# A hybrid HGRN2/mLSTM layer on 8 cores: the sample's mLSTM state products move from the chunks' two PSUM banks to the projection ring

**Profiler page.** The page is one execution under the profiler, slowest core; times in us unless marked ns, Lnnn a source line. Parts: engine busy times, 40 slices in busy tenths (PEclk is TensorE's granted clock), DMA queues, the critical chain, the costliest instruction groups (busy, mean ns, idle before and its releaser), DMA issues.

```text
span 958.0 us, 21206 instructions; the slowest of 8 cores (951.7 to 958.0 us)
## 1 busy us (share of the span) xinstructions
PE 823.8 (86%) x6699; PEld 488.0 (51%) x6699; DVE 611.9 (64%) x1299; ACT 516.9 (54%) x1008; POOL 260.6 (27%) x407
## 2 busy tenths in 40 slices
PE   1288998989899999888898899879997999799996
PEld 1234666555655656564555455545554565444442
DVE  4175577766767677764677567765776467666555
ACT  2267758585968778465456355535553455222221
POOL 2161020313141313413434304342333334201000
PEclk9989999989999999899999999999999999899998
DMA  8996433435373554524445233433353466745442
GB/s 163 225 229 116 73 48 90 97 85 111 88 163 99 122 93 111 147 72 114 112 120 125 84 100 110 121 102 85 97 129 125 87 135 144 187 154 189 141 159 104
DMA packets 80599, 116.39 MB, mean 121 GB/s; under 512 B 5554, under 2 KB 63454, under 8 KB 78832
## 3 DMA queue, kind: packets, MB, share of 16 engines
q1 hardware_dynamic: 68528, 88.29, 30.5%
q0 software_dynamic: 10816, 26.24, 17.9%
q10 hardware_dynamic: 1152, 0.52, 0.2%
HBM read 105.46 MB, written 35.81 MB: 147 GB/s over the span
## 4 chain that ended last, share of the span: by engine, by line
PE 60%; DVE 14%; issue 10%; ACT 7%; DMA 4%; POOL 3%; DVEq 0%; SPq 0%; ACTq 0%; POOLq 0%
DMA arena<-xp 4%; PE bD L2309 3%; PE bA L2309 3%; PE bC L546 3%; PE bA L546 3%; PE bB L2309 3%; PE bC L2309 3%; PE bD L1566 3%; PE bB L546 3%; PE bB L1566 2%; PE bD L546 2%; PE bA L1566 2%; DVE mixT L922 2%; PE bC L1566 2%; DVE arena L998 2%
## 5 line engine op out<-in xcount | busy, mean ns | idle before, releaser
L2003 DVE SCALAR_TENSOR_TENSOR arena<-arena,gbc,bUT 128x514 f32<-128x514 f32 x60 | 44.9, 748 | 57.5 <-PE bUT L1659 57.1
L2015 DVE SCALAR_TENSOR_TENSOR arena<-arena,gbc,bUT 128x512 f32<-128x512 f32 x64 | 47.5, 743 | 43.6 <-PE bUT L1681 43.3
L492 POOL TENSOR_TENSOR arena<-arena 64x1024 bf16<-64x1024 bf16 x8 | 15.1, 1886 | 186.4 <-DVE arena L1026 186.4
L1867 ACT ACTIVATE arena<-arena 128x256 bf16<-128x256 f32 x64 | 26.8, 418 | 69.5 <-DVE arena L2008 68.9
L1552 POOL TENSOR_TENSOR arena<-arena 128x4 f32<-128x4 f32 (+1 forms) x20 | 18.8, 941 | 131.6 <-DVE arena L2069 131.6
L1522 POOL TENSOR_TENSOR mixT<-arena 128x512 bf16<-128x512 f32 (+1 forms) x40 | 38.6, 986 | 57.5 <-DVE arena L2230 57.5
L998 DVE SCALAR_TENSOR_TENSOR arena<-arena,bUT 128x128 f32<-128x128 f32 x120 | 41.6, 347 | 17.6 <-PE bUT L596 7.1
L811 ACT ACTIVATE arena<-arena 128x128 bf16<-128x128 f32 x128 | 44.7, 396 | 10.7 <-DVE arena L998 7.9
L546 PE MATMUL bA<-hT,wbuf 128*128 128x512 bf16 (+1 forms) x200 | 44.8, 362 | 6.5 <-DVE hT L220 2.5
L546 PE MATMUL bC<-hT,wbuf 128*128 128x512 bf16 (+1 forms) x216 | 46.0, 350 | 4.0 <-DVE hT L220 1.6
L500 POOL TENSOR_TENSOR arena<-arena 128x2048 f32<-128x2048 f32 (+1 forms) x10 | 29.2, 2919 | 73.1 <-DVE arena L1048 73.1
(11 more groups left out here) (507 smaller groups left out, 2215.8 us busy)
## 6 DMA issues: line engine op xcount, KB each, us to landing
arena<-sC SPq DMA_DIRECT2D x64, 256.0 KB, 2.9
oCs<-arena SPq DMA_DIRECT2D x64, 256.0 KB, 3.1
mixT<-rsd SPq DMA_DIRECT2D x8, 1056.0 KB, 8.5
wbuf<-xp SPq DMA_DIRECT2D x16, 512.0 KB, 4.2
wbuf<-w_h POOLq DMA_DIRECT2D x12, 512.0 KB, 8.2
ohs<-arena SPq DMA_DIRECT2D x6, 1024.0 KB, 5.1
arena<-xp SPq DMA_DIRECT2D x10, 512.0 KB, 12.0
hT<-w_out POOLq DMA_DIRECT2D x8, 512.0 KB, 8.8
```

Source lines behind the costliest of these rows:

```text
L2003: e.scalar_tensor_tensor(out=Cst, in0=Cst, scalar=gbc[:, 4 * (j - 1) + i, hm:hm + 1], in1=U, op0=ALU.mult, op1=ALU.add)._wait_ge(s["mU_p"] ...
L2015: e.scalar_tensor_tensor(out=Cin[r % 3], in0=Cin[r % 3], scalar=gbc[:, 16 + b, hm:hm + 1], in1=bUT.rearrange("p (a b) -> p a b", a=2)[:, : ...
```

**Old kernel.**

- time, median of 3 runs: 957.1 us
- profiled execution, its own time: 959.54 us
- span of the slowest core (core 1): 958.0 us
- spans of the eight cores: 951.7 to 958.0 us
- granted TensorE clock, mean of each core: 0.974 to 0.978 of full speed
- TensorE matmul busy: 823.8 us (86%)
- VectorE busy: 611.9 us (64%)
- ScalarE busy: 516.9 us (54%)
- GpSimd busy: 260.6 us (27%)
- chain that ended last, TensorE / VectorE / issue: 60% / 14% / 10%
- state products of chunks, L1659: 128 matmuls, 450.7 to 850.0 us
- state products of rounds, L1681: 128 matmuls, 452.9 to 851.3 us
- TensorE busy, 530 to 630 us and 630 to 730 us: 89.36 us and 88.03 us
- VectorE busy in the same stretches: 66.62 us and 66.93 us

**Reference program.**

```python
def step(carry, inp):                       # one chunk of one head
    C, nv, m = carry
    ...
    s = jnp.einsum('bthd,bjhd->btjh', qc, kc) * Dm
    num = inter[..., None] * jnp.einsum('bthk,bhkv->bthv', qc, C) + jnp.einsum('btjh,bjhv->bthv', s, vc)
    ...
    C_new = dec[..., None, None] * C + jnp.einsum('bjh,bjhk,bjhv->bhkv', wC, kc, vc)
    n_new = dec[..., None] * nv + jnp.einsum('bjh,bjhk->bhk', wC, kc)

# _layer: the inputs of the mLSTM
proj = jnp.dot(h, w_in) + b_in
hq, hf, hi, hz, mu, mz, mo, mi, mf = jnp.split(proj, SPLIT_IDX, axis=-1)
xc = silu(conv(mu));  q, k = blockdiag(xc, wq), blockdiag(xc, wk);  v = blockdiag(mu, wv)
y_m = (_head_rms(sigmoid(mo) * h_m, mnorm_g) + skip * xc) * silu(mz)
out = x + gate[:, None] * jnp.dot(mix, w_out)
```

**Patch.** The state product of a round no longer goes to `bUT` but to one bank of the ring, both halves (2 x 256 columns) in the same bank. Each of the 64 rounds is a new use `("R", r, 0)` in `m_bank_use`, freed by `up_v`. The wait of the chunk's product for `up_v` and that of the round's product for `C_v` go away. The order of the instructions on each engine stays. In the last iteration with chunks, the uses of the output tiles are listed in between the rounds, as they are issued.

```diff
@@ m_bank_use
+            ck = bk and n % 5 != 0
+            rnd = lambda i: [("R", 16 * (n // 5) + 4 * (n % 5 - 1) + i, 0)] * ck
-            m_bank_use += t_use[:1] * early + [("mz", f, 0)] * (fr and f > 1) + (t_use[1:] if early else t_use) + [("mu", f + 1, 1)] * two
-            m_bank_use += [("o", i, half) for i in range(4) for half in range(2)] * (it == NM)
-            m_bank_use += [("mz", f, 1)] * fr + [("cv", f, 0), ("cv", f, 1)] * own + [("mo", f, 0)] * (fr and f % 5 != 1) + [("mo", f, 1)] * pr
+            m_bank_use += t_use[:1] * early + [("mz", f, 0)] * (fr and f > 1) + rnd(0) + (t_use[1:] if early else t_use) + [("mu", f + 1, 1)] * two
+            o_use = lambda i: [("o", i, half) for half in range(2)] * (it == NM)
+            m_bank_use += o_use(0)
+            m_bank_use += [("mz", f, 1)] * fr + [("cv", f, 0), ("cv", f, 1)] * own + rnd(1) + o_use(1) + [("mo", f, 0)] * (fr and f % 5 != 1) + [("mo", f, 1)] * pr + rnd(2) + o_use(2)
             m_bank_use += [("cv", f + 1, 0), ("cv", f + 1, 1)] * two
-            m_bank_use += [("q", f, 0), ("q", f, 1), ("k", f, 0), ("k", f, 1), ("K", f, 0), ("V", f, 0)] * fr + [("K", f, 1), ("V", f, 1)] * pr
+            m_bank_use += [("q", f, 0), ("q", f, 1), ("k", f, 0), ("k", f, 1), ("K", f, 0), ("V", f, 0)] * fr + rnd(3) + o_use(3) + [("K", f, 1), ("V", f, 1)] * pr
@@ m_bank_free
+                    "R": ("up_v", u + 1),
@@ pe_m_chunk
-            if 16 * hm + 4 * (j - 1) + i:
-                e.wait_ge(s["up_v"], 16 * hm + 4 * (j - 1) + i)
@@ pe_m_round
-            e.wait_ge(s["C_v"], 4 * pgroups(n) + i + 1)
+            bank = pe_m_bank(e, "R", r)
             for kc in range(2):
-                ins = e.matmul(bUT[:, kc * 512:kc * 512 + 256], lhsT=kx2[r % 2][:, kc * 128:(kc + 1) * 128], rhs=vxs2[hm % 2][:, 0:256], start=True, stop=True)
+                ins = e.matmul(bank[:, kc * 256:kc * 256 + 256], lhsT=kx2[r % 2][:, kc * 128:(kc + 1) * 128], rhs=vxs2[hm % 2][:, 0:256], start=True, stop=True)
@@ dve_m_round
-            e.scalar_tensor_tensor(out=Cin[r % 3], in0=Cin[r % 3], scalar=gbc[:, 16 + b, hm:hm + 1], in1=bUT.rearrange("p (a b) -> p a b", a=2)[:, :, 0:256],
+            e.scalar_tensor_tensor(out=Cin[r % 3], in0=Cin[r % 3], scalar=gbc[:, 16 + b, hm:hm + 1], in1=m_bank_of("R", r, 0).rearrange("p (a b) -> p a b", a=2),
```

More of the change, by code:

```diff
@@ L1344, in m_bank_free @@
                     "mo": ("to_a", banks_before(u) + j + 1), "V": ("v_v", banks_before(u) + j + 1), "A": ("St_v", u + 1),
-                    "T": ("t1_v", 2 * out_index(u) + 2), "muT": ("mut_v", convs_before(u) + 1), "bt": ("bufT_v", 1), "o": ("og_v", two)}[kind]
+                    "T": ("t1_v", 2 * out_index(u) + 2), "muT": ("mut_v", convs_before(u) + 1), "R": ("up_v", u + 1), "bt": ("bufT_v", 1), "o": ("og_v", two)}[kind]
         def w_place(hm, part):
```

**Outcome.** Run time went up by 0.86%.

The kernel after took 966.7 us (median; 957.2 us before): ratio 1.0086, 95% interval 1.0073 to 1.0100, so 8 us slower by the ratio. In some executions of any of these kernels the cores of one die show a lower clock and take longer (one of the four after: 989.4 us); the medians keep them, the ratios leave them out. The prediction was 961.9 us, with a range of 953 to 968. Timed a second time beside the experiments, the ratio was again 1.0086 (1.0071 to 1.0102), and the median 966.1 us.

A forecast was written before the change was run, and what follows sets the result against it. TensorE was taken as nearly always busy from 450 to 860 us, so only its waits count. Gains of 2.6 and 2.4 us against losses of 8 and 1.8 us gave +4.8 us: 961.9 us, range 953 to 968.

The forecast's parts named there:

- the product's wait for the chunk's update, 9.1 us, goes, but only part of it is gained: Round's state product: its 22 waits for the chunk update, 9.1 us, vanish; a later wait for GpSimd or VectorE absorbs part.
- the last four rounds keep 2.6 us: Four last rounds, where only output tiles follow: about 2.6 us of the removed wait stays gained.
- the three sample iterations keep 2.4 us together: Three iterations projecting the sample: one wait of 0.71 us each and a little of the others stay gained, 2.4 us together.
- the next up-projection waits for the V bank and starts 1.3 us later, 1.0 us net, in eight iterations: Next iteration's first up-projection takes VectorE's V bank, starts 1.3 us later, recovers 0.3 us; 8 us over 8 iterations.
- the same delay costs 0.45 us in each of the four iterations that end a head: Four iterations that end a head: the shifted ring costs 0.45 us each, 1.8 us together.

The follow-up runs named there:

- both repairs: Kernel after, with conv products' banks exchanged in 8 iterations and round 3 of 8 iterations back in the chunk's banks outside the ring; ratio 1.0003 to the kernel before.

**Why the prediction was right in its direction, and which steps missed.**

In this part and the next ones a round is the step that updates one of the 64 sample states, four to an iteration (round 0 to round 3), and its product is the matmul that the change moved to the ring. A way is the time from the start of one round's product to the start of the next, from the traces of cores 0, 2 and 4, first iteration left out. Ordinary iterations project prompt tokens only; three others project the sample tokens, and the last four rounds run between output tiles. The mz bank holds a gate projection that ScalarE reads, the V bank the values that VectorE reads.

**The main cause.** The change made the kernel slower by 0.86% because 64 more uses of a ring of four banks changed which earlier reader each projection waits for. Two of these new waits carry the loss, each in eight iterations: the first conv product waits 1.2 us for ScalarE's read of the mz bank, and the next up-projection 0.9 us for VectorE's read of the V bank. By the ways they cost 5.6 and 7.1 us. With the two conv banks exchanged and round 3 of eight iterations given back to its old banks, 56 of the 64 rounds still in the ring, the ratio fell from 1.0086 to 1.0003 (0.9993 to 1.0013). With the product left in its old banks and only the ring's order and waits changed, it was 1.0160. It is the order of owners and not the product's place that costs. The lower clock of TensorE (1.2 instead of 2.4 GHz) cannot be the cause: between the first and the last round the cores passed 14.1 us at it before, 20.1 us after and 21.3 us with both repairs, which yet took the time of the kernel before.

**The step "the product's wait for the chunk's update, 9.1 us, goes, but only part of it is gained": right in kind.** The wait disappeared from the trace of the kernel after. What was gained by the ways is some 3.0 us in the last rounds and 1.3 us in the sample iterations, both without the clock's part, and 1.4 us at round 3 of the eleven ordinary iterations (0.13 us each), where the prediction had said that all was absorbed.

**The step "the last four rounds keep 2.6 us": right in kind, a little too small.** The four ways gained 4.0 us, of which about 1 us is the clock: in the second of them its mean was 0.76 on core 2 before and 0.82 after, and the way 11.97 and 10.19 us. The other 3.0 us are more than the waits shown, since a wait that the trace shows as 0.71 us had moved the product's start by 0.88 us (1.10 us behind the product ahead of it, 0.22 us without the wait), as matmuls behind each other start before the one ahead is shown to end. With only the rounds of the iterations that end a head in the ring, the kernel took 0.9952 of the time before: the gain is real and was covered by the loss.

**The step "the three sample iterations keep 2.4 us together": wrong for this change, in size.** They gained 0.36, 0.46 and 0.47 us on the cores that kept their full clock, 1.3 us together. Where only they and the last rounds used the ring, they gained 0.93, 1.00 and 0.99 us, 2.9 us together: the wait itself was sized well, and the ring uses of the other rounds took more than half of its gain back. The way behind each grew by 0.48 us after and by 0.44 us with only those rounds in the ring. Part of that is the clock, which fell on this way in 16 of 24 places before (eight cores, three iterations) and in all 24 after; what the rest is, no run shows.

**The step "the next up-projection waits for the V bank and starts 1.3 us later, 1.0 us net, in eight iterations": right, a little too large.** The trace after shows 0.9 us of idle time ahead of it, and the way from round 3 to the next round 0 grew by 0.88 us. The delay ahead of it is there too: the k product waits 0.29 us for the output gate's read, and VectorE's k cast 0.34 us for the k product. With round 3 out of the ring the growth was gone (7.72 us, 7.69 before).

**The step "the same delay costs 0.45 us in each of the four iterations that end a head": wrong.** The ways into them shrank, by 0.16 to 0.38 us on the cores at full clock. The wait for V moved to the transposes of the last tokens (0.8 us), in the place of two waits of the kernel before, 0.60 and 0.27 us.

**The step that is missing: the first conv product.** This is the step that failed most. The prediction said of the shifted ring only what happens at the end of an iteration, and put the first conv product at nothing. The round's use behind the first mz product moves the first conv product onto that mz bank, which ScalarE reads late, since GpSimd frees the buffer that it writes to. This was in the profile before: ScalarE's read had waited 2.16 us for GpSimd and started after the first conv product. It costs 0.70 us in each of eight iterations, 5.6 us. With the two conv banks exchanged, the way from round 0 to round 1 was as before (5.52 us).

**The sum.** Predicted -2.6 - 2.4 + 8 + 1.8 = +4.8 us. By the ways: -4.0 at the end, -0.6 in the sample iterations, +1.4 behind them, +7.1 for V, +5.6 for mz, -1.4 at round 3 of eleven: +8.1 us, where the ratio says 8.2 (about 1 us at the end and some of the sample terms are the clock). The direction was right and the time lay in the range, but the median came out at 966.7 us and not at 961.9: the missing conv wait adds 5.6 us and the smaller gain around the sample iterations 3.2 us, and the other terms came out 5.5 us lower than predicted. That the sum still fell into the range is in part such cancelling.

The Trainium skill, "PSUM — Partial Sum Buffer", section "PSUM bank collisions raise a hardware error", tells kernels to guard PSUM by semaphores, in the simple version bank by bank. Each use of a ring bank here waits for its last reader in this way; no run took such a wait away, so none shows what happens without.

The Trainium skill, "Perfetto Trace Analysis", section "Matmuls", advises independent matmul groups to rotate through different PSUM banks so that emptying one overlaps the next group. The last rounds agree (0.8 to 0.95 us gained in each of three); in eight ordinary iterations the same rotation cost about 1.5 us each, as it changed whose bank the other products take.

**What stays open.** The timed gains of the single repairs, 2.4 us for the exchanged conv banks and 3.3 us for round 3 given back, are less than their 5.2 and 4.6 us by the ways, while both together give 8.0 us timed and 9.0 us by the ways. The intervals of the single ones are wide (about 2 us to either side). The ways are medians of three cores and leave out what hits one core and the first iteration, the time is that of the slowest of eight. How much of the missing gain with both repairs is the lower clock stays open too.

**What to carry to other kernels.**

A buffer ring in order of issue costs nothing only while buffers also come free in time in that order: before adding a use, write down for every later use whom it then waits for, and look in the trace when that reader really ends, the slow ones (an engine that itself waits for a third) first. A wait taken off a busy engine is worth only what no later wait of the same iteration collects. A use can be put in where no late reader comes up behind it (here the rounds of the iterations that end a head) and left out elsewhere: this gave 0.5% where the change in full cost 0.9%. Before a small difference is read from one trace, the granted clock of the same stretch belongs beside it.

**What the runs showed of the hardware.**

The granted clock is not the same from core to core of one execution, and a low stretch can fall into a short, idle part. With both repairs, the way from round 1 to round 2 of a sample iteration took 3.53 us on core 0 and 2.20 us on core 2. Shortly ahead of it TensorE had been idle for 1.64 us on core 0 and for 1.68 us on core 2. The stretches of core 0 from 525 to 530 and from 530 to 535 us, then of core 2 from 520 to 525 and from 525 to 530 us (window, its length, busy us and instructions of PE, PEld, DVE, ACT and POOL, granted clock, DMA share, GB/s):

```profile
525.00:530.00 5.00, 3.86 (x20) 2.58 (x21) 0.97 (x3) 1.50 (x4) 3.04 (x10) 0.66 0.48 151
530.00:535.00 5.00, 3.59 (x22) 1.78 (x22) 2.40 (x7) 2.50 (x7) 0.00 (x0) 1.00 0.35 107
```

```profile
520.00:525.00 5.00, 3.26 (x34) 2.01 (x32) 2.86 (x6) 3.04 (x9) 4.48 (x10) 1.00 0.38 123
525.00:530.00 5.00, 3.84 (x26) 2.20 (x24) 2.44 (x6) 2.85 (x8) 0.67 (x2) 1.00 0.31 80
```

A mean of 0.66 in five us means that most of them passed at the lower of the two levels (0.5 of full speed, 1.2 GHz), the rest at the upper (2.4 GHz). The Trainium skill, "TensorE: Matmul & The Clock Gate", section "What's actually happening", calls the lower level the default, which activity lifts. The fall on core 0 came behind an idle stretch, as that says, but core 2 kept its full clock behind the same idle stretch, so the idle stretch alone does not decide it. Such falls came more often with the round's product in the ring: the mean clock was 0.976 before and 0.972 to 0.973 after, and 0.975 with the ring's order alone and the product in its old banks.
